# Second block of a two-block kernel: the queries' root mean square applied as the scale of the attention's exponential

## Chip, cores and metric
One core of a Trainium2 chip. The metric is device microseconds of one execution; the table below gives three runs of the kernel before and the span of the profiled execution.

## The reference, cut to what matters
The program runs two transformer blocks on 512 tokens of width 1024, in float32. The change is in the second block's attention. Sixteen meta tokens are put ahead of the 512; eight query heads and two key heads of 128 dimensions are made, normalised by their root mean square, multiplied by a learned weight per dimension and rotated:

```python
q = apply_axial_rope(rmsnorm(q, q_norm_g[l]), tabs)
k = apply_axial_rope(rmsnorm(k, k_norm_g[l]), tabs)
...
s = jnp.einsum('bqhgd,bkhd->bhgqk', qb, k) * scale
p = jax.nn.softmax(s, axis=-1)
return jnp.einsum('bhgqk,bkhd->bqhgd', p.astype(v.dtype), v)
```

The root mean square of a query row is one number for each token and head. The rotation is linear, and so are the scores; so the number may be applied to the rows of scores instead.

## The kernel before, in words
Heads lie transposed, dimensions on the 128 partitions and tokens in the free dimension: 512 tokens for queries (Qr, part of the buffer BG), 528 for keys (kT, part of M). The stage around the change is `p_middle`, `v_middle`, `s_middle` and `g_middle` (lines 3230 to 3260), one for each engine: PE, DVE, ACT and POOL. Each weaves jobs, which are Python generators, with a background stream, `p_second` and its kin (from line 2713): granules of 24 matmuls that project 128 columns of the second block (8 query heads, attention gates "a", the recurrence's inputs "x" and so on). `weave` (line 149) steps every live job once per round, in their order, and then the background stream twice, which is one granule. So the order of each engine's queue is fixed when the program is written; only semaphores decide the times.

The first weave has ten rope jobs, four at a time: heads 0 and 1 are keys, 2 to 9 queries. For head n:

- ACT squares the head into a buffer (line 2900).
- PE sums the squares over the partitions by a product with a matrix of ones (line 2879), 512 columns wide, so that every partition has the sum: tile "rs". Tiles of this stage take wide PSUM banks from the list `pairs`, first in, first out: 2, 4, 6.
- ACT takes the root out of PSUM (line 2904), which also frees the bank.
- DVE inverts it (line 2916) and multiplies head, learned weight and inverse (line 2919).
- PE multiplies by a constant matrix that swaps the halves of a rotation (line 2888): tile "ro".
- POOL multiplies the head by the cosines (`g_rope`, line 2941), DVE multiplies "ro" by the sines (line 2926), then adds (line 2929).

By the rounds, DVE's queue has: steps of heads 0 and 1 up to their adds, inverse and multiply of head 2, a granule's low half, steps of head 2, inverse of head 3, and so on; heads 4 and 5 stand ahead of the inverse of head 6 in the same way. PE's queue has: rotations 0 and 1, sum 3, a granule, rotation 2, a granule, rotation 3, sums 4 and 5, a granule, sum 6, a granule, rotations 4 and 5, sum 7, a granule, rotation 6.

Each granule's weights are split for accuracy: ACT copies the high part, DVE or POOL (in turn) takes the low one (L265 and L255 in the profile, which are helpers' lines; PE's matmuls are L271, transposes L275).

The second weave has eight attention heads, two at a time, four steps of 128 query rows each. A step: PE makes scores of 128 x 528 (`scores`, line 2957), DVE takes the negated maximum of each row (line 3013), ACT the exponential with that as bias, and its row sums (line 3066), DVE divides by the sum (lines 3018 and 3020), PE transposes, DVE copies out of PSUM (line 3027).

Of the kernel before, what the change touches and what calls it, by code (L numbers as in the profile page):

```python
# [13 lines left out]
ACT = mybir.ActivationFunctionType  # L14
AX = mybir.AxisListType
MUL, ADD, SUB, MAX, MIN = ALU.mult, ALU.add, ALU.subtract, ALU.max, ALU.min

P = 128
D = 1024
T = 512  # L20
NT = 4
# [27 lines left out]
BU, BQKV, BZ, BGA, BGB, NWC, N1G, N2G, QNG, KNG, CB2, LAM = 0, 8, 32, 40, 48, 56, 57, 65, 73, 74, 75, 83  # L49
# [120 lines left out]
def build(nc, a, cst_d, rope_d, out):  # L170
    ctx = ExitStack()
    with ctx:
# [27 lines left out]
        sm = sb("sm", [P, 640])  # L200
# [17 lines left out]
        ones = cst[:, C_ONE:C_ONE + P]  # L218
        rot = cst[:, C_ROT:C_ROT + P]
        eps5 = cst[:, C_EPS5:C_EPS5 + 1]  # L220
        eps6 = cst[:, C_EPS6:C_EPS6 + 1]

        def pcol(n):
            return pc[:, n:n + 1]
# [15 lines left out]
        p = Queue(None, sem("pe_end"))  # L240
        v = Queue(sem("dve_own"), sem("dve_end"))
        s = Queue(sem("act_own"), sem("act_end"))
        g = Queue(sem("pool_own"), sem("pool_end"))
# [10 lines left out]
        def tt(E, o, x, y, op):  # L254
            return E.e.tensor_tensor(o, x, y, op)  # L255

        def ts(E, o, x, s1, s2, op0, op1):
            return E.e.tensor_scalar(o, x, s1, s2, op0, op1) if op1 is not None else E.e.tensor_scalar(o, x, s1, None, op0)  # L258

        def stt(o, x, c, y, op0, op1):  # L260
            return v.e.scalar_tensor_tensor(out=o, in0=x, scalar=c, in1=y, op0=op0, op1=op1)  # L261

        def act(o, x, f, bias=0.0, scale=1.0, accum=None):
            if f == ACT.Copy:
                return s.e.activation(o, x, f, scale=scale)  # L265
            if accum is None:
                return s.e.activation(o, x, f, bias=bias, scale=scale)  # L267
            return s.e.activation(o, x, f, bias=bias, scale=scale, accum_out=accum)  # L268

        def mm(o, l, r, start=True, stop=True):  # L270
            return p.e.matmul(o, lhsT=l, rhs=r, start=start, stop=stop, skip_group_check=True)  # L271
# [105 lines left out]
        sd, rs = sm[:, 56:60], sm[:, 60:64]  # L377
# [2278 lines left out]
        def wide(t):  # L2656
            return t.at[:, 512 - HALF:512 + HALF]

        def halves(t, l, r):
            mm(t.at[:, 512 - HALF:512], l, r[:, 0:HALF])  # L2660
            return mm(t.at[:, 512:512 + HALF], l, r[:, HALF:NTK])
# [204 lines left out]
        def gran_of(n):  # L2866
            return at_gran[("k", n) if n < 2 else ("q", n - 2)]

        def p_rope(n, f, pairs):
            while f.out <= gran_of(n):  # L2870
                yield
            x, meta = HEADS[n]
            z = sqs[n % 4]
            yield
            b = pairs.pop(0)
            t = B.tile(("rs", n), b, wide=True)
            room(t)
            p.wait_ge(rsq_done, n + 1)
            (halves(t, ones, z) if meta else mm(t.at[:, 0:512], ones, z[:, 0:T])).then_inc(t.filled)
            pairs.append(b)  # L2880
            yield
            yield
            xx = x[:, 16:528] if meta else x
            b = pairs.pop(0)
            t = B.tile(("ro", n), b, wide=True)
            room(t)
            p.wait_ge(rn_done, n + 1)
            mm(t.at[:, 0:512], rot, xx).then_inc(t.filled)
            pairs.append(b)

        def s_rope(n, f):
            while f.out <= gran_of(n):
                yield
            x, meta = HEADS[n]
            size = NTK if meta else T
            z = sqs[n % 4][:, 0:size]
            s.wait_ge(*B[GRAN[gran_of(n)]].free())
            if n > 3:
                s.wait_ge(kq_done, n - 3)
            act(z, x, ACT.Square).then_inc(rsq_done)  # L2900
            yield
            t = B["rs", n]
            s.wait_ge(*t.full())
            act(z, wide(t) if meta else t.at[:, 0:512], ACT.Sqrt, scale=1.0 / P, bias=eps6).then_inc(t.drained)
            yield
            yield

        def v_rope(n, f):
            while f.out <= gran_of(n):
                yield  # L2910
            x, meta = HEADS[n]
            z = sqs[n % 4][:, 0:NTK if meta else T]
            yield
            yield
            v.wait_ge(*B["rs", n].free())
            v.e.reciprocal(z, z).then_inc(v.up())
            v.wait_ge(*v.now)
            v.wait_ge(qg_done, 1)
            stt(x, x, pcol(KNG) if meta else qg, z, MUL, MUL).then_inc(rn_done)
            yield  # L2920
            xx, z = x[:, 16:528] if meta else x, sqs[n % 4][:, 0:T]
            t = B["ro", n]
            v.wait_ge(*t.full())
            v.wait_ge(c_rp, 32)
            v.wait_ge(rn_done, n + 1)
            tt(v, z, t.at[:, 0:512], ropeS, MUL).then_inc(t.drained)
            v.wait_ge(*t.free())
            v.wait_ge(rc_done, n + 1)
            tt(v, xx, xx, z, ADD).then_inc(kq_done)

        def g_rope(n, f):
            while f.out <= gran_of(n):
                yield
            x, meta = HEADS[n]
            yield
            yield
            yield
            xx = x[:, 16:528] if meta else x
            g.wait_ge(*B["ro", n].full())
            g.wait_ge(c_rp, 32)  # L2940
            tt(g, xx, xx, ropeC, MUL).then_inc(rc_done)


# [61 lines left out]
        def v_attn(h, f):  # L3005
            j, mine = h % 2, []

            def largest(i):
                t, mxc = B["sc", h, i], mxs[:, 4 * (h % 4) + i:4 * (h % 4) + i + 1]
                mine.append(pbs[len(f.pb) % 3])  # L3010
                f.pb.append((h, i))
                v.wait_ge(*t.full())
                v.e.tensor_reduce(mxc, wide(t), AX.X, MAX, negate=True).then_inc(max_done[j])  # L3013

            def divided(i):
                smc = sms[:, 4 * (h % 4) + i:4 * (h % 4) + i + 1]
                v.wait_ge(exp_done[j], 4 * (h // 2) + i + 1)
                v.e.reciprocal(smc, smc).then_inc(v.up())
                v.wait_ge(*v.now)
                ts(v, mine[i], mine[i], smc, None, MUL, None).then_inc(prob_done[j])  # L3020

            def taken(i):
                u = B["pT", h, i]
                v.wait_ge(*u.full())
                if h > 1:
                    v.wait_ge(*B["ao", h - 2].full())
                v.e.tensor_copy(pts[j][:, 0:4, i * P:(i + 1) * P], four(u.at)).then_inc(u.drained)

            for i in range(NT + 1):
                if j:  # L3030
                    if i:
                        divided(i - 1)
                    yield
                if i < NT:
                    largest(i)
                if i:
                    taken(i - 1)
                yield
                if not j:
                    if i < NT:  # L3040
                        divided(i)
                    yield
            while f.out <= at_gran["a", h]:
                yield
            t = B["ao", h]
            v.wait_ge(*t.full())
            v.wait_ge(*B["a", h].free())
            tt(v, Kr[:, h, :], t.at, Kr[:, h, :], MUL).then_inc(t.drained)

        def s_attn(h, f):  # L3050
            j = h % 2
            for i in range(NT + 1):
                if j:
                    yield
                if i:
                    s.wait_ge(*B["pT", h, i - 1].full())
                    t = B["sc", h, i - 1]
                    act(pts[j][0:16, 4, (i - 1) * P:i * P], t.at[0:16, 896:1024], ACT.Copy).then_inc(t.drained)
                if i < NT:
                    col, c = 4 * (h % 4) + i, len(f.pb)  # L3060
                    pb = pbs[c % 3]
                    f.pb.append((h, i))
                    s.wait_ge(max_done[j], 4 * (h // 2) + i + 1)
                    if c > 2:
                        s.wait_ge(*B[("pT",) + f.pb[c - 3]].full())
                    act(pb, wide(B["sc", h, i]), ACT.Exp, bias=mxs[:, col:col + 1], accum=sms[:, col:col + 1]).then_inc(exp_done[j])
                yield
                if not j:
                    yield
            while f.out <= at_gran["a", h]:  # L3070
                yield
# [598 lines left out]
```

## Time and profile before

| | us |
|---|---|
| span of the profiled execution | 2192.2 |
| three runs | 2192.39, 2195.66, 2205.09 |
| median of them | 2195.66 |
| PE busy | 1996.9 (91%) |
| DVE busy | 954.4 (44%) |
| ACT busy | 655.9 (30%) |
| POOL busy | 434.3 (20%) |

The profiled execution's own time lies at its span, near the shortest run. Times in the profile count from the start of the span. PE's busy share says little of where time can be had; the chain that ended last, and the stretches in which PE stands idle, say more.

### The profile page before, as it was taken

The numbers are of one execution on the slowest core, as the hardware profiler recorded it, in microseconds if no ns is written. First come the engines' busy times: TensorE is split into PE (matmuls) and PEld (weight loads), VectorE is DVE, ScalarE is ACT, GpSimd is POOL, SyncE is SP. The second block draws the span as 40 slices with busy tenths as digits, with TensorE's granted clock in tenths as the row PEclk, the third lists the DMA queues.
The fourth block names the chain that finished last, engine by engine and source line by source line (L and its number), as shares of the span: only waits on it lengthen the run. The fifth ranks groups of instructions, "written<-read, shape, count | busy, mean of one in ns | idle before, by whom it ended". The sixth has DMA issues, their size and how long they took to land.

```text
span 2192.2 us, 22948 instructions
## 1 busy us (share of the span) xinstructions
PE 1996.9 (91%) x9520; PEld 1444.4 (66%) x9520; DVE 954.4 (44%) x1382; ACT 655.9 (30%) x981; POOL 434.3 (20%) x310
## 2 busy tenths in 40 slices
PE   7999989999999798888878889998879899999999
PEld 5887878888877643333333347677746687888787
DVE  7774475532536622101001154746635884222333
ACT  5554322323333111000000133352226753222221
POOL 5431231423325011111111022211002220000121
PEclk9998999999999899889889899999989899999999
DMA  5761433123243499999999953111111134232210
GB/s 172 257 159 39 96 67 69 39 77 64 59 150 135 194 378 413 404 407 408 406 409 412 386 200 115 39 49 49 53 44 39 39 125 154 87 105 92 101 58 39
DMA packets 97654, 361.02 MB, mean 165 GB/s; under 512 B 9850, under 2 KB 34588, under 8 KB 85256
## 3 DMA queue, kind: packets, MB, share of 16 engines
q1 hardware_dynamic: 86800, 335.14, 42.8%
q0 software_dynamic: 8240, 19.00, 2.5%
q10 hardware_dynamic: 2504, 5.35, 0.8%
q8 instruction: 78, 1.28, 0.2%
q14 instruction: 32, 0.26, 0.0%
HBM read 338.74 MB, written 29.10 MB: 168 GB/s over the span
## 4 chain that ended last, share of the span: by engine, by line
PE 78%; DVE 11%; issue 5%; ACT 5%; DMA 0%; POOL 0%; ACTq 0%; SPq 0%; DVEq 0%; POOLq 0%
PE ps L271 74%; PE ps L275 5%; DVE ST L255 2%; DVE H L261 1%; ACT ST L267 1%; ACT L267 1%; DVE WL L255 1%; DVE ST L992 1%; DVE BG L261 1%; ACT M L267 1%; DVE sm L3013 0%; DVE BG L255 0%; DVE ML L255 0%; ACT M L268 0%; DVE H L258 0%
## 5 line engine op out<-in xcount | busy, mean ns | idle before, releaser
L271 PE MATMUL ps<-W,BG 128*64 128x512 f32 x672 | 202.3, 645 | 32.0 <-issue 32.0
L271 PE MATMUL ps<-XH,WS 128*128 128x512 f32 x704 | 218.5, 392 | 0.0
L271 PE MATMUL ps<-HTH,WL 128*128 128x512 f32 x448 | 180.2, 402 | 0.0
L271 PEld LDWEIGHTS ps<-XH,WS 128*128 128x128 f32 x704 | 133.5, 190 | 27.8
L2183 DVE COPY BG<-ps 128x512 f32<-128x512 f32 x32 | 22.1, 692 | 295.3 <-PE ps L271 295.3
L265 ACT ACTIVATE BG<-ps 128x512 f32<-128x512 f32 x48 | 28.6, 595 | 380.1 <-PE ps L275 346.5
L271 PEld LDWEIGHTS ps<-W,BG 128*64 128x64 f32 x672 | 61.4, 148 | 122.3 <-issue 120.9
L271 PE MATMUL ps<-M,BG 128*64 128x512 f32 (+1 forms) x336 | 124.8, 558 | 17.4 <-issue 10.2
L271 PE MATMUL ps<-XL,WS 128*128 128x512 f32 x352 | 138.3, 393 | 1.8 <-DVE XL L255 1.8
L271 PE MATMUL ps<-X2H,GV 128*128 128x512 f32 (+1 forms) x512 | 129.9, 344 | 0.0
L271 PE MATMUL ps<-ST,BG 128*64 128x512 f32 (+2 forms) x304 | 106.9, 574 | 13.4 <-issue 13.4
L271 PE MATMUL ps<-WS,HH 128*128 128x512 f32 x352 | 109.6, 393 | 2.6 <-issue 2.6
L271 PEld LDWEIGHTS ps<-HTH,WL 128*128 128x128 f32 x448 | 87.7, 196 | 19.8
L271 PE MATMUL ps<-X2L,GV 128*128 128x512 f32 (+1 forms) x256 | 95.9, 375 | 4.4 <-DVE H L261 4.1
L271 PEld LDWEIGHTS ps<-X2H,GV 128*128 128x128 f32 x512 | 89.9, 193 | 13.8 <-issue 2.6
L255 POOL TENSOR_TENSOR WS<-W,WS 128x1024 fp32r<-128x1024 f32 x11 | 26.3, 2395 | 366.8 <-ACT WS L265 366.8
L261 DVE SCALAR_TENSOR_TENSOR BG<-ST,pc,BG 128x512 f32<-128x512 f32 x72 | 78.5, 1091 | 46.9 <-ACT BG L265 45.1
L271 PE MATMUL ps<-HT,BG 128*64 128x512 f32 x208 | 87.2, 643 | 9.5 <-issue 9.5
L255 DVE TENSOR_TENSOR BG<-ps,ST 128x512 f32<-128x512 f32 x22 | 15.2, 692 | 181.0 <-PE ps L271 181.0
L271 PE MATMUL ps<-U,BG 128*64 128x512 f32 x224 | 85.7, 632 | 7.5 <-issue 7.5
L275 PEld LDWEIGHTS ps<-cst,BG 64*128 64x128 f32 (+1 forms) x448 | 55.7, 194 | 55.9 <-issue 50.5
L267 ACT ACT_TABLE_LOAD x66 | 84.7, 1283 | 25.0 <-PE ps L271 19.6
(392 smaller groups left out, 4406.6 us busy)
## 6 DMA issues: line engine op xcount, KB each, us to landing
W<-in_w SPq DMA_DIRECT2D x42, 2048.0 KB, 26.8
W<-in_w_in SPq DMA_DIRECT2D x27, 2048.0 KB, 14.1
ST<-in_w SPq DMA_DIRECT2D x14, 2048.0 KB, 25.7
U<-in_w SPq DMA_DIRECT2D x14, 2048.0 KB, 27.1
M<-in_w SPq DMA_DIRECT2D x13, 2048.0 KB
HT<-in_w SPq DMA_DIRECT2D x13, 2048.0 KB, 27.7
W<-in_w_ffn_in SPq DMA_DIRECT2D x22, 1024.0 KB, 7.7
ypad<-BG SPq DMA_DIRECT2D x23, 512.0 KB, 15.1
```

The source lines that it names most:

```text
L255: return E.e.tensor_tensor(o, x, y, op)
L261: return v.e.scalar_tensor_tensor(out=o, in0=x, scalar=c, in1=y, op0=op0, op1=op1)
L265: return s.e.activation(o, x, f, scale=scale)
L267: return s.e.activation(o, x, f, bias=bias, scale=scale)
L271: return p.e.matmul(o, lhsT=l, rhs=r, start=start, stop=stop, skip_group_check=True)
L275: return p.e.transpose(o, x, ident[0:n, 0:n])
L992: v.e.tensor_reduce(o, z, AX.X, ADD, negate=True).then_inc(v.up())
L2183: v.e.tensor_copy(hs[j], t.at).then_inc(t.drained)
```

## The change
For query heads the sum of squares is made in another shape: four products with one column of ones, so that token rows lie on the partitions, 128 x 4 for a head. DVE copies them to `rq`, 32 columns for all heads. The root and the inverse are taken once, at the end of the stage. The learned weight is multiplied once into the rotation matrix and the cosines, behind the keys' rotations, which still use both as they were. In the attention each row maximum is multiplied by the row's number, which is also the exponential's scale. The keys stay as they are.

```diff
+        rq = sm[:, 544:576]
+        gained, rroot_done, q_scaled = (rn_done, 3), (rsq_done, 11), (kq_done, 11)
...
         def p_rope(n, f, pairs):
...
-            (halves(t, ones, z) if meta else mm(t.at[:, 0:512], ones, z[:, 0:T])).then_inc(t.filled)
+            if meta:
+                halves(t, ones, z).then_inc(t.filled)
+            else:
+                for i in range(NT):
+                    y = mm(t.at[:, i:i + 1], z[:, i * P:(i + 1) * P], ones[:, 0:1])
+                y.then_inc(t.filled)
...
-            p.wait_ge(rn_done, n + 1)
+            if meta:
+                p.wait_ge(rn_done, n + 1)
+            else:
+                p.wait_ge(*gained)
...
         def s_rope(n, f):
...
-            t = B["rs", n]
-            s.wait_ge(*t.full())
-            act(z, wide(t) if meta else t.at[:, 0:512], ACT.Sqrt, scale=1.0 / P, bias=eps6).then_inc(t.drained)
-            yield
-            yield
+            if meta:
+                t = B["rs", n]
+                s.wait_ge(*t.full())
+                act(z, wide(t), ACT.Sqrt, scale=1.0 / P, bias=eps6).then_inc(t.drained)
+            yield
+            yield
+            if n == 9:
+                for m in range(2, 10):
+                    s.wait_ge(*B["rs", m].free())
+                act(rq, rq, ACT.Sqrt, scale=1.0 / P, bias=eps6).then_inc(rsq_done)
...
         def v_rope(n, f):
...
-            v.wait_ge(*B["rs", n].free())
-            v.e.reciprocal(z, z).then_inc(v.up())
-            v.wait_ge(*v.now)
-            v.wait_ge(qg_done, 1)
-            stt(x, x, pcol(KNG) if meta else qg, z, MUL, MUL).then_inc(rn_done)
+            t = B["rs", n]
+            if meta:
+                v.wait_ge(*t.free())
+                v.e.reciprocal(z, z).then_inc(v.up())
+                v.wait_ge(*v.now)
+                stt(x, x, pcol(KNG), z, MUL, MUL).then_inc(rn_done)
+            else:
+                v.wait_ge(*t.full())
+                v.e.tensor_copy(rq[:, 4 * (n - 2):4 * (n - 1)], t.at[:, 0:4]).then_inc(t.drained)
             yield
...
             tt(v, xx, xx, z, ADD).then_inc(kq_done)
+            if n == 1:
+                v.wait_ge(*B["ro", 0].full())
+                v.wait_ge(qg_done, 1)
+                ts(v, rot, rot, qg, None, MUL, None).then_inc(v.up())
+                v.wait_ge(*v.now)
+                ts(v, ropeC, ropeC, qg, None, MUL, None).then_inc(rn_done)
+            if n == 9:
+                v.wait_ge(*rroot_done)
+                v.e.reciprocal(rq, rq).then_inc(kq_done)
...
         def g_rope(n, f):
...
+            if not meta:
+                g.wait_ge(*gained)
             tt(g, xx, xx, ropeC, MUL).then_inc(rc_done)
...
             def largest(i):
...
-                v.e.tensor_reduce(mxc, wide(t), AX.X, MAX, negate=True).then_inc(max_done[j])
+                v.e.tensor_reduce(mxc, wide(t), AX.X, MAX, negate=True).then_inc(v.up())
+                v.wait_ge(*v.now)
+                v.wait_ge(*q_scaled)
+                tt(v, mxc, mxc, rq[:, 4 * h + i:4 * h + i + 1], MUL).then_inc(max_done[j])
...
-                    act(pb, wide(B["sc", h, i]), ACT.Exp, bias=mxs[:, col:col + 1], accum=sms[:, col:col + 1]).then_inc(exp_done[j])
+                    act(pb, wide(B["sc", h, i]), ACT.Exp, bias=mxs[:, col:col + 1], scale=rq[:, 4 * h + i:4 * h + i + 1],
+                    accum=sms[:, col:col + 1]).then_inc(exp_done[j])
```

## Rows read from the trace of the kernel before

**Rows 1.** The chain that ended last, whole span, shares by engine.
```profile
PE 78%; DVE 11%; issue 5%; ACT 5%; DMA 0%; POOL 0%; ACTq 0%; SPq 0%; DVEq 0%; POOLq 0%
```

**Rows 2.** DVE groups, 1320 to 1445 us: busy us, mean ns, idle before.
```profile
L2916 DVE RECIPROCAL ST<-ST 128x512 f32<-128x512 f32 x8 | 26.8, 3344 | 0.0
...
L261 DVE SCALAR_TENSOR_TENSOR BG<-BG,sm,ST 128x512 f32<-128x512 f32 x8 | 7.0, 870 | 0.3
```

**Rows 3.** PE's timeline, first place: start us, duration us, idle before and releaser.
```profile
1354.65 1.88 PE L271 MATMUL ps<-M,cst 128*128 128x512 f32 x4
1356.36 1.02 PE L271 MATMUL ps<-ST,cst 128*128 128x512 f32 x2
...
1366.28 1.32 PE L271 MATMUL ps<-BG,cst 128*128 128x512 f32 x2 [3.32 <-DVE BG L261]
...
1370.39 0.66 PE L271 MATMUL ps<-X2H,GV 128*128 128x512 f32 x2
```

**Rows 4.** DVE's timeline, first place.
```profile
1359.44 2.64 DVE L255 TENSOR_TENSOR M<-M,ST 128x512 f32<-128x512 f32 x1
1362.01 3.34 DVE L2916 RECIPROCAL ST<-ST 128x512 f32<-128x512 f32 x1
```

**Rows 5.** PE's timeline, second place.
```profile
1388.93 1.88 PE L271 MATMUL ps<-BG,cst 128*128 128x512 f32 x4
...
1400.56 1.47 PE L271 MATMUL ps<-BG,cst 128*128 128x512 f32 x2 [3.32 <-DVE BG L261]
```

**Rows 6.** One stretch behind the first stall: busy by engine, granted clock, DMA.
```profile
1366.30:1370.40 4.10, 4.10 (x10) 2.77 (x11) 2.03 (x3) 0.00 (x0) 1.28 (x1) 0.59 0.00 0
```

**Rows 7.** The chain between 1430 and 1650 us, shares by line.
```profile
by line: PE ps L271 61.3%; PE ps L275 7.1%; DVE H L261 6.3%; DVE sm L3013 4.5%; ACT M L268 2.9%; DVE ST L3027 2.6%; DVE H L258 2.2%; DVE M L258 1.8%; issue 1.8%; ACT L267 1.7%; ACT ST L265 1.5%; ACT BG L267 1.4%; DVE GV L255 1.1%; DVE ST L2
```

**Rows 8.** DVE's timeline, second place: the add of head 5.
```profile
1393.73 2.64 DVE L255 TENSOR_TENSOR BG<-BG,ST 128x512 f32<-128x512 f32 x1
```

**Rows 9.** Small DVE groups of the whole span: busy us, mean ns, idle before.
```profile
L1188 DVE COPY sm<-ps 128x4 f32<-128x4 f32 x8 | 1.2, 154 | 1.7 <-PE ps L271 1.6
...
L258 DVE TENSOR_SCALAR M<-M,sm 128x528 f32<-128x528 f32 x32 | 17.3, 541 | 1.1
...
L255 DVE TENSOR_TENSOR sm<-sm 128x16 f32<-128x16 f32 x16 | 2.8, 175 | 0.5
```

**Rows 10.** PE's timeline in the first block, around one-column products.
```profile
525.00 1.15 PE L271 MATMUL ps<-sm,cst 32*128 32x128 f32 x8
526.08 1.05 PE L271 MATMUL ps<-cst,ST 128*128 128x1 f32 x8
527.06 1.84 PE L271 MATMUL ps<-sm,cst 32*128 32x128 f32 x8
528.83 1.87 PE L271 MATMUL ps<-cst,ST 128*128 128x1 f32 x8
530.56 0.77 PE L271 MATMUL ps<-HTL,WHS 128*128 128x512 f32 x1
...
534.12 0.43 PE L271 MATMUL ps<-HTH,WL 128*128 128x512 f32 x1
```

**Rows 11.** ACT's table loads in the page's groups.
```profile
L267 ACT ACT_TABLE_LOAD x66 | 84.7, 1283 | 25.0 <-PE ps L271 19.6
```

**Rows 12.** ACT groups of the whole span, two operands per partition and one.
```profile
L267 ACT ACTIVATE ST<-ps,pc 128x512 f32<-128x512 f32 x24 | 16.5, 687 | 56.8 <-PE ps L271 56.7
...
L267 ACT ACTIVATE HT<-ps,pc 128x512 f32<-128x512 f32 x4 | 3.1, 764 | 2.2 <-PE ps L275 2.2
```

**Rows 13.** Timeline of DVE and POOL in two stretches.
```profile
85.78 2.42 POOL L255 TENSOR_TENSOR WL<-W,WHU 128x1024 fp32r<-128x1024 f32 x1 [3.56 <-ACT WHU L265]
85.96 2.27 DVE L258 TENSOR_SCALAR sm<-sm 128x32 f32<-128x32 f32 x1
...
1485.15 0.70 DVE L3013 TENSOR_REDUCE sm<-ps 128x1 f32<-128x528 f32 x1
...
1485.55 2.34 POOL L255 TENSOR_TENSOR GV<-W,GV 128x1024 fp32r<-128x1024 f32 x1 [21.13 <-ACT GV L265]
```

More of the change, by code:

```diff
@@ L2924, in v_rope @@
             v.wait_ge(c_rp, 32)
-            v.wait_ge(rn_done, n + 1)
+            if meta:
+                v.wait_ge(rn_done, n + 1)
             tt(v, z, t.at[:, 0:512], ropeS, MUL).then_inc(t.drained)
```

## The prediction, written before the changed kernel was run
> **What bounds the kernel now.** I read the chain of waits first. TensorE (PE) holds 78% of it, VectorE (DVE) 11%, ScalarE (ACT) 5% [rows 1]. So an operation taken from DVE is worth something only where PE stood still for it. The change touches two stages: the normalisation and rotation of ten heads (about 1342 to 1430 us) and the attention (1430 to 1650 us).
>
> In the first stage the DVE groups show eight reciprocals of 512 columns at 3.34 us and eight gain multiplies at 0.87 us [rows 2], 33.7 us that the change takes away. PE's timeline shows what that costs now: after the rotations of heads 0 and 1 (1354.65), the sum of squares of head 3 (1356.36) and a granule of projection matmuls, PE stands 3.32 us until DVE has multiplied head 2 [rows 3]. DVE is late because reciprocal 2 stands in its queue behind the four rotation steps of heads 0 and 1 [rows 4]. The same comes back for head 6, from 1388.93 to 1400.56 [rows 5]. These are the stage's only stalls of weight. Each has a tail: from 1366.3 to 1370.4 the granted clock is 0.59, much of it at the lower of the two levels, 1.2 and 2.4 GHz [rows 6]. In those 4.11 us PE starts one full-width fp32 product and seven projection matmuls, normally 0.855 us (two take 1354.65 to 1356.36) and 7 x 0.2325 us; a granule is 24 of these, 5.58 us (1356.36 to the stall's start at 1362.96 is 6.60, less the 1.02 of the sum) [rows 3]. 4.11 less 2.48 is 1.63 us lost.
>
> In the attention, DVE's maximum (line 3013) has 4.5% of the chain between 1430 and 1650 us, 9.9 us, or 15 links of 0.62 to 0.72 us, of 32 maxima in all; ACT's exponential has 2.9%, 8 links of 0.79 us [rows 7].
>
> **The change, part by part.** *What goes.* Both stalls as they stand: after the change PE's rotation of heads 2 to 9 waits only for the gain having been folded in, once. Before, rotation 0 to rotation 2 took 11.63 us plus the tail of 1.63 after it: 13.26. For heads 4 to 6 it is the same 13.26.
>
> *The bank that is now freed late.* This decides the sign. The wide PSUM banks rotate as 2, 4, 6 over the sequence sums 0, 1, 2, rotations 0, 1, sum 3, rotations 2, 3, sums 4, 5, 6, rotations 4, 5, sum 7, and so on. So sum 3 takes the bank of sum 2, and sum 7 that of sum 6. Before, ACT's root drained those at once. Now DVE's copy drains them, and in DVE's order the copy of sum 2 stands where reciprocal 2 stood: behind both rotation steps of heads 0 and 1, and behind the two folds. Those steps need PE's rotations 0 and 1, so they can't come earlier. PE has issued the two rotations after 1.71 us and then waits at sum 3; behind it in PE's queue is a whole granule that used to hide this very time. The other sums that reuse a bank of a sum (4, 8) and the rotations have a granule in between, so they don't wait.
>
> How long: DVE's second add ends 7.43 us after rotation 0 starts (1359.44 + 2.64, less 1354.65) [rows 3, 4], and 7.44 us after rotation 4 (1393.73 + 2.64, less 1388.93) [rows 5, 8]. I take both as they are, POOL's work beside them included. At sum 3 the folds follow: 128 columns, between the 0.15 us of a 4-column copy and the 0.54 us of 528 columns (I take 0.23), and 512 columns, 0.5 us; then the copy, 0.15 us; PE starts about 0.1 us after DVE (1362.01 + 3.34 + 0.87 against 1366.28) [rows 2, 3, 4, 9]. So sum 3 starts 8.4 us after rotation 0, sum 7 starts 7.7 us after rotation 4. PE will have stood 6.7 and 6.0 us by then, and 3.32 us was enough to lower the clock.
>
> *Sums in the new form.* Four products of one column, eight pieces with their weight loads. The first block has the same form, 128x1: eight records, which are four products, took 0.98 us at full clock (526.08 to 527.06) and 1.73 us at the lower one (528.83 to 530.56); the eight dense matmuls behind took 3.56 us (530.56 to 534.12) instead of 8 x 0.2325, 1.70 us lost [rows 10]. After the change sum 3, its granule and the tail take 1.73 + 5.58 + 1.70 = 9.01 us. Place one: 8.4 + 9.0 = 17.4 against 13.26, **+4.2 us**. Place two: 7.7 + 9.0 = 16.7, **+3.4 us**. Without the lower clock each would be 2.5 us less; if POOL frees the adds 0.3 us earlier, 0.3 less. The other six sums cost 0.98 for 0.855: **+0.7 us**; were each at the lower clock with its tail, 2.5 each. For these single sums I take the full clock, as the group at 526.08 ran at it although small products from 525.00 on stood before it.
>
> The Trainium skill (TensorE: Matmul & The Clock Gate, section "A second HAM failure mode: psum-queue depth-cycling") says that frequent short pauses between groups of matmuls can make the clock swing between its levels. By that rule the six groups would cost 2.5 us each as well; it is the third rival below.
>
> *Costed at nothing.* Eight gain multiplies, reciprocals and ACT roots beyond the stalls: other engines had room. The one root of 32 columns on ACT, put among the sigmoids, brings up to two table loads of 1.28 us [rows 11] where the interleaved roots had brought some too; PE's granules of 5.58 us hide it. If that cover went, it would cost up to 2.9 us. DVE's last reciprocal, 32 columns, is a sixteenth of 3.34 us and stands before the first maximum, which waits for scores. The wait of POOL's cosine multiply on the folds ends before its rotation is there. No DMA is added or moved.
>
> *Attention.* Each maximum now waits for its own end and is followed by a 128x1 multiply: 0.175 us for 16 columns [rows 9] plus 0.03: 0.20 us for whoever waits. Bounds: 0.15 and 0.28. 15 links x 0.20 = **+3.0 us**. What is queued behind on DVE (PSUM copies, the division) slips too, but the chain doesn't pass through the other 17 maxima. Each exponential reads a second per-partition operand, the scale. Identity with two such operands took 0.764 us, functions with one 0.687 [rows 12]: 8 x 0.08 = **+0.6 us**. Were all 32 of both on the path: 9 us; were only the last five maxima (each step of the stretch from 1614 us hangs on one): 1 us.
>
> *A held multiply.* While POOL runs a two-input operation a DVE operation of 32 columns took 2.27 us, until POOL's 2.42 us was over [rows 13]. At 1485.15 a maximum runs while POOL's low half of a granule starts at 1485.55 [rows 13]; both hang on the same exponential before them, so they shift together, and the new multiply falls behind POOL's start. It would end near 1488.2 instead of 1486.3, and this maximum is a link of the chain: **+1.95 us** (0 to 2.2).
>
> **Sum.** 4.2 + 3.4 + 0.7 + 3.0 + 0.6 + 1.95 = 13.9 us. Against the profiled execution, 2192.2 us of span, that is 2206.1; the shortest of the three runs shown, 2192.39, is near that span, the median 2195.66 lies 3.5 above it. On the median: **2209.6 us**, 0.63% more. About 0.5% (11 us) is what a measurement of this kernel can tell from no change. The likeliest case's own range is 2206 to 2214.
>
> **The rivals.**
> *The gain comes as meant (other side).* One mechanism: DVE's copy of sums 2 and 6 frees the bank before PE reaches sums 3 and 7. It decides at 1.71 us after rotations 0 and 4; the copy would have to stand ahead of the rotation steps. Against it: DVE's order in the trace (reciprocal 2 begins at 1362.01, after both adds). Then 2 x (3.32 + 1.63) = 9.9 us go, and with 1.0 more for eight sums and 5.6 in the attention the sum is -3.3 and the time 2192.4, not slower. Chance 0.12.
> *The stall comes, the clock holds.* For it: no row has a pause of 6 us in this stage; against it, both shorter pauses of now lowered the clock. Then 2 x 2.5 us less: 2204.6, inside 0.5%. The same result comes if the attention's links have slack that I don't see. Chance 0.22.
> *The one-column groups lower the clock themselves.* Sums 4 and 5 follow each other, and 8 and 9: two microseconds of small products like the pair from 525.00 to 527.06, after which the clock was low [rows 10]. Two places x 2.5 us: 2214.6; all six sums: 2224.6. Against it: each group stands among dense matmuls. Chance 0.16. By the rule of the Trainium skill named above (TensorE: Matmul & The Clock Gate) it would be all six.
>
> **How the numbers follow.** The forecast has 0.50. Its cases, and the third rival, are mostly over 11 us: slower 0.60. The clock's case and the other side's are inside: 0.36. Faster by over 0.5% would need more than the 9.9 us of both stalls with the attention's cost hidden: 0.04. The range takes in the clock's rival with the attention at its lower bounds, the first of the third rival's prices, and some of the spread of the three runs: 2198 to 2217.
>
> **What would show it.** In the changed profile: PE idle 6 to 7 us before a 128x1 product twice, released by DVE's copy; a lower clock in the granules behind; no wait of a rotation for DVE; eight long DVE reciprocals gone (two stay for the keys); 32 multiplies of 128x1 on DVE, one of about 2 us; exponentials of 0.78 us. Wrong if those sums start within 2 us of the rotations, or if the stage from the first key's reciprocal to the first scores is shorter than 87 us.

## The result, and the profile after

| kernel | median | ratio to before | 95% interval |
|---|---|---|---|
| before | 2195.40 us (20 runs) | | |
| after | 2209.35 us (20 runs) | 1.0059 | 1.0048 to 1.0069 |

The change made the kernel slower by 0.6%, 13.95 us on the medians. One of the 20 runs of after took 4982.68 us; ratio and interval leave it out, and without it the median is 2209.32 us. The profiled execution of after took 2218.16 us (span 2216.3): its first sum of the keys already starts at 1351.41 us against 1340.89 before, 10.5 us later, ahead of everything that the change touches. Over all profiles of this study that start lies between 1339.7 and 1351.4 us. So lengths of stages are compared, between landmarks on the timelines, and never one profile's absolute time with another's:

| stage | before | after | difference | predicted |
|---|---|---|---|---|
| first stage: keys' first sum to first scores | 1340.89 to 1429.70 = 88.81 | 1351.41 to 1448.44 = 97.03 | +8.22 | +8.3 |
| attention: first scores to the start of the last gate multiply on DVE | to 1654.39 = 224.69 | to 1678.98 = 230.54 | +5.85 | +5.55 |
| from there to the end of the span | 537.8 | 537.3 | -0.5 | 0 |

**The first stage.** What PE waited for between 1320 and 1700 us, before (columns: us in total, times, longest):

```profile
PE ps L271 <- ACT ST L265: 7.3, 18, 0.8
PE ps L271 <- DVE BG L261: 6.6, 2, 3.3
```

The same view after:

```profile
PE ps L271 <- DVE sm L2939: 11.0, 2, 5.9
...
PE ps L271 <- ACT ST L265: 10.3, 18, 2.9
```

The two waits for DVE's gain multiply (L261) are gone, and two longer ones for DVE's copy of the sums (L2939) stand in their place. Where they stand, on PE's timeline of after (start us, duration us, then in brackets the idle time before and who ended it):

```profile
1365.20 1.88 PE L271 MATMUL ps<-M,cst 128*128 128x512 f32 x4
1372.93 1.87 PE L271 MATMUL ps<-cst,ST 128*128 128x1 f32 x8 [5.85 <-DVE sm L2939]
1374.66 0.77 PE L271 MATMUL ps<-X2L,GV 128*128 128x512 f32 x1
...
1383.06 1.02 PE L271 MATMUL ps<-BG,cst 128*128 128x512 f32 x2
...
1404.18 1.88 PE L271 MATMUL ps<-BG,cst 128*128 128x512 f32 x4
1411.19 1.70 PE L271 MATMUL ps<-cst,ST 128*128 128x1 f32 x8 [5.14 <-DVE sm L2939]
...
1420.92 1.02 PE L271 MATMUL ps<-BG,cst 128*128 128x512 f32 x2
```

The 128x1 products at 1372.93 and 1411.19 are sums 3 and 7: they start 7.73 and 7.01 us after rotations 0 and 4. Before, sum 3 followed the rotations at once and the pause came after the granule [rows 3, 5]. Rotations 2 and 6, at 1383.06 and 1420.92, now wait for nothing. The releaser, on DVE's timeline of after:

```profile
1369.97 2.11 DVE L255 TENSOR_TENSOR M<-M,ST 128x512 f32<-128x512 f32 x1
1372.01 0.27 DVE L258 TENSOR_SCALAR cst<-cst,sm 128x128 f32<-128x128 f32 x1
1372.32 0.49 DVE L258 TENSOR_SCALAR ST<-ST,sm 128x512 f32<-128x512 f32 x1
1372.72 0.15 DVE L2939 COPY sm<-ps 128x4 f32<-128x4 f32 x1
```

The copy of 0.15 us stands where the reciprocal of 3.34 us stood [rows 4], behind the second add and the two folds (L258, the learned weight into matrix and cosines). The stall leaves a tail. Windows of after (us, then busy time and instructions of PE, PEld, DVE, ACT, POOL, the granted clock, DMA share, GB/s):

```profile
1375.00:1381.00 6.00, 6.00 (x16) 4.63 (x16) 0.00 (x0) 0.00 (x0) 0.00 (x0) 0.53 0.00 0
1381.00:1391.00 10.00, 10.00 (x45) 7.58 (x43) 3.02 (x5) 3.85 (x7) 1.69 (x2) 1.00 0.00 0
...
1412.00:1418.40 6.40, 6.40 (x19) 5.20 (x19) 0.00 (x0) 0.00 (x0) 0.00 (x0) 0.51 0.00 0
```

PE is fully busy, but at 0.53 and 0.51 of the clock, that is nearly all of it at 1.2 GHz. In 6 us that costs nearly 3 us, where the shorter pauses of before cost 1.63 us [rows 6].

**The attention.** The multiply behind each maximum, in the groups of DVE after 1448 us (busy us, mean ns, idle before), and the place with the longest one, on the timeline of all engines:

```profile
L255 DVE TENSOR_TENSOR sm<-sm 128x1 f32<-128x1 f32 x32 | 7.7, 241 | 1.1
```

```profile
1505.05 0.70 DVE L3045 TENSOR_REDUCE sm<-ps 128x1 f32<-128x528 f32 x1
...
1505.44 2.33 POOL L255 TENSOR_TENSOR GV<-W,GV 128x1024 fp32r<-128x1024 f32 x1 [21.41 <-ACT GV L265]
1505.78 2.01 DVE L255 TENSOR_TENSOR sm<-sm 128x1 f32<-128x1 f32 x1
1507.83 0.79 ACT L268 ACTIVATE M<-ps,sm 128x528 f32<-128x528 f32 x1 [2.48 <-DVE sm L255]
...
1508.91 0.81 PE L271 MATMUL ps<-M,BG 128*128 128x264 f32 x1 [2.93 <-ACT ST L265]
```

Most of the 32 multiplies take 0.15 or 0.16 us; the one at 1505.78 ends with POOL's operation (1507.77), and the exponential and, behind it, PE wait for it. PE's pause is 2.93 us; it was 0.79 us at the same place before:

```profile
1486.88 1.16 PE L271 MATMUL ps<-M,BG 128*128 128x264 f32 x4 [0.79 <-ACT ST L265]
```

The 7.2 us behind the longer pause, in after, run at a clock of 0.66:

```profile
1508.90:1516.10 7.20, 6.90 (x33) 6.23 (x33) 2.83 (x6) 1.14 (x3) 0.00 (x0) 0.66 0.00 0
```

### The profile page after: what moved, and what is told of

It reads as the page before. It is cut to its first block, busy times and chain, and to the rows that moved or that the text cites. A ratio compares the mean times of both kernels' runs of the same rounds, so it can differ in the third digit from the quotient of the medians.

```text
span 2216.3 us, 23054 instructions
## 1 busy us (share of the span) xinstructions
PE 2007.7 (91%) x9568; PEld 1459.7 (66%) x9568; DVE 933.0 (42%) x1409; ACT 653.4 (29%) x974; POOL 434.6 (20%) x310
## 4 chain that ended last, share of the span: by engine, by line
PE 78%; DVE 11%; issue 5%; ACT 5%; DMA 0%; POOL 0%; ACTq 0%; SPq 0%; DVEq 0%; POOLq 0%
PE ps L271 74%; PE ps L275 4%; DVE ST L255 2%; DVE H L261 1%; ACT ST L267 1%; ACT L267 1%; DVE WL L255 1%; DVE BG L261 1%; DVE ST L992 1%; ACT M L267 1%; DVE BG L255 0%; DVE sm L3045 0%; ACT M L268 0%; DVE ML L255 0%; DVE H L258 0%
## 5 line engine op out<-in xcount | busy, mean ns | idle before, releaser
L261 DVE SCALAR_TENSOR_TENSOR BG<-ST,pc,BG 128x512 f32<-128x512 f32 x72 | 69.1, 959 | 54.2 <-ACT BG L265 52.3
```

## The experiments

Each theory of the prediction is a place in the code, so each can be taken away alone. Stage lengths in the table come from each kernel's profile by the landmarks above; medians and ratios are against runs of before on the same chip (median 2195.27 us for the first four, 2195.23 us for the others).

| kernel | median, us | ratio (95%) | first stage, us | attention, us |
|---|---|---|---|---|
| before | 2195.4 | | 88.81 | 224.69 |
| after | 2209.35 | 1.0059 (1.0048 to 1.0069) | 97.03 | 230.54 |
| first stage alone, copies late | 2202.16 | 1.0040 (1.0024 to 1.0056) | 95.66 | 226.26 |
| attention alone | 2201.55 | 1.0030 (1.0016 to 1.0044) | 89.25 | 232.27 |
| copies early | 2194.0 | 0.9989 (0.9977 to 1.0001) | 78.79 | 232.52 |
| copies early, no multiply | 2187.16 | 0.9966 (0.9954 to 0.9978) | 78.79 | 227.68 |
| copy of sum 2 alone early | 2201.21 | 1.0023 (1.0008 to 1.0038) | 87.22 | 232.99 |
| copies early, sums issued twice | 2204.68 | 1.0041 (1.0025 to 1.0056) | 90.62 | 231.43 |
| copies early, maximum in PSUM | 2188.68 | 0.9964 (0.9950 to 0.9978) | 78.79 | 226.22 |
| copies early, attention as before | 2184.44 | 0.9945 (0.9931 to 0.9959) | 78.79 | 224.54 |

### The copies one round earlier in DVE's order

```diff
             z = sqs[n % 4][:, 0:NTK if meta else T]
             yield
+            if not meta:
+                t = B["rs", n]
+                v.wait_ge(*t.full())
+                v.e.tensor_copy(rq[:, 4 * (n - 2):4 * (n - 1)], t.at[:, 0:4]).then_inc(t.drained)
             yield
...
-            else:
-                v.wait_ge(*t.full())
-                v.e.tensor_copy(rq[:, 4 * (n - 2):4 * (n - 1)], t.at[:, 0:4]).then_inc(t.drained)
```

> The changed kernel, with DVE's copy of each query head's four sums put one weave round earlier, ahead of the rotation steps of the two heads before it. Nothing of the computation is left out. Theory (the bank of sums 2 and 6 is freed too late, and that is what PE stands for): both stalls of the changed kernel go, and the two of the kernel before don't come back; the stage from the keys' first sum to the first scores falls from 97.0 us (88.8 before) to 78 to 80 us, no rotation or sum waits for DVE over 0.5 us, and the time is about 17 us under the changed kernel, 0.997 to 0.999 of the kernel before, as the attention keeps its 5.9 us. Rival (the one-column sums themselves, or a clock lowered by them, are what costs): the stage stays at 90 us or more with the copy early.

Median 2194.0 us, 15.4 us below after (some 17 expected) and not to be told from before. PE's and DVE's timelines of this kernel:

```profile
1356.48 1.88 PE L271 MATMUL ps<-M,cst 128*128 128x512 f32 x4
1358.19 0.95 PE L271 MATMUL ps<-cst,ST 128*128 128x1 f32 x8
...
1364.66 1.02 PE L271 MATMUL ps<-BG,cst 128*128 128x512 f32 x2
```

```profile
1353.97 0.15 DVE L2933 COPY sm<-ps 128x4 f32<-128x4 f32 x1
...
1361.28 2.17 DVE L255 TENSOR_TENSOR M<-M,ST 128x512 f32<-128x512 f32 x1
```

Sum 3 follows the rotations after 1.71 us, without a pause, because the copy (1353.97) is over before the rotations start. Rotation 0 to rotation 2 takes 8.18 us instead of 17.86. At place two it is 8.18 us (1385.78 to 1393.96) instead of 16.74. These two differences, 9.68 and 8.56, are 18.24 us, and the first stage is shorter by 97.03 less 78.79, 18.24 us: the two places are all of it. Between 1360 and 1400 us PE is busy all the time at full clock:

```profile
1360.00:1400.00 40.00, 40.00 (x182) 31.46 (x181) 19.60 (x23) 12.34 (x17) 14.50 (x9) 1.00 0.22 77
```

So the order of one 0.15 us copy decides the sign of the whole first stage: 8.2 us slower than before, or 10.0 us faster.

### The first stage alone, and the attention alone

The first stage alone (the attention is put back to that of before):

```diff
-                v.e.tensor_reduce(mxc, wide(t), AX.X, MAX, negate=True).then_inc(v.up())
-                v.wait_ge(*v.now)
-                v.wait_ge(*q_scaled)
-                tt(v, mxc, mxc, rq[:, 4 * h + i:4 * h + i + 1], MUL).then_inc(max_done[j])
+                v.e.tensor_reduce(mxc, wide(t), AX.X, MAX, negate=True).then_inc(max_done[j])
...
-                    act(pb, wide(B["sc", h, i]), ACT.Exp, bias=mxs[:, col:col + 1], scale=rq[:, 4 * h + i:4 * h + i + 1],
-                    accum=sms[:, col:col + 1]).then_inc(exp_done[j])
+                    act(pb, wide(B["sc", h, i]), ACT.Exp, bias=mxs[:, col:col + 1], accum=sms[:, col:col + 1]).then_inc(exp_done[j])
```

> The changed kernel with the attention of before: the multiply of each maximum and the exponential's scale are left out, so the queries' rows are not normalised. Theory (two separate costs): the first stage keeps 97.0 us, the attention goes back from 230.5 to 224.7 us, the time is 1.0037 of before, 8.2 us. Rival (the later stage is long because the earlier one shifted it against transfers and POOL): the attention stays above 229 us.

The attention alone is the kernel before with the same edit of the attention the other way round, and a column of ones as the factor:

```diff
+            v.e.memset(rq, 1.0).then_inc(ones_done)
...
+                v.wait_ge(ones_done, 1)
+                tt(v, mxc, mxc, rq[:, 4 * h + i:4 * h + i + 1], MUL).then_inc(max_done[j])
```

> The kernel before, with only the attention of the change: each maximum is multiplied by a column of ones and the same column is the exponential's scale; the result is the same function. Theory: first stage 88.8 us as before, attention 230.5 us: 5.9 us more, of which one multiply held by POOL for 2 us, near 1485 us, and the rest 15 or 16 links of 0.2 us and eight of 0.09. Rival (the links have slack and only the held multiply costs): attention 226.5 to 227.5 us.

Measured: 2202.16 and 2201.55 us, that is 6.9 and 6.3 us above before. The two add up to 13.2 of the change's 13.95 us, as independent parts would; each of the two is uncertain by some 3 us. The first rival falls (attention 226.26 us, not above 229), and the second by its number (232.27 us, not 226.5 to 227.5). Stages scatter by 1 to 2 us between profiles: the first stage is 95.66 us with the first stage alone and 97.03 us in after, the attention 232.27 and 230.54 us. The first of these lies behind the pauses. They are as long as in after (5.85 and 5.14 us), but from sum 3 to rotation 2 it took 9.19 us, 10.13 in after, and from sum 7 to rotation 6 9.29 us, 9.73 in after. Where the attention scatters, the last experiment shows.

### Only the copy of sum 2 early

```diff
-            if not meta:
+            if n == 2:
                 t = B["rs", n]
...
-            else:
+            elif n > 2:
```

(against the kernel with both copies early.)

> Only the copy of sum 2 is moved ahead of the rotation steps; the copy of sum 6 stays where the change puts it. Forecast's theory: the two places are independent and each costs what its own timeline shows. In the profile of the change rotation 0 to rotation 2 took 17.86 us, with the copies early 8.18 us: 9.7 us go at place one, nothing at place two (sum 7 still about 7.0 us after rotation 4, PE idle about 5 us). First stage 97.0 - 9.7 = 87.3 us, time 2209.4 - 9.7 = 2199.7 us. Rival (the lower clock of place two is carried over from place one): place two shrinks too, by the 3 us of its tail, first stage about 84 us, time about 2197 us.

The first stage took 87.22 us (87.3 expected). Place one is gone, place two stands as in after, at PE:

```profile
1385.49 1.88 PE L271 MATMUL ps<-BG,cst 128*128 128x512 f32 x4
1392.51 1.87 PE L271 MATMUL ps<-cst,ST 128*128 128x1 f32 x8 [5.13 <-DVE sm L2943]
...
1402.11 1.02 PE L271 MATMUL ps<-BG,cst 128*128 128x512 f32 x2
```

Sum 7 starts 7.02 us after rotation 4 and the distance to rotation 6 is 16.62 us, so the lower clock of place two isn't carried over from place one; that rival falls. The median, 2201.21 us, is 8.1 us below after's where 9.7 were expected, which is within its uncertainty of some 3 us; in its profile the attention also took 232.99 us, 2.4 more than after's.

### Every query sum issued twice

```diff
-                for i in range(NT):
+                for i in range(2 * NT):
+                    i %= NT
                     y = mm(t.at[:, i:i + 1], z[:, i * P:(i + 1) * P], ones[:, 0:1])
```

(in the kernel with the copies early.)

> The copies early, and each of the eight query sums is issued twice over (same result written twice). Theory that the one-column groups cost only their own time: 8 x 0.81 us (a single group at full clock in the profile of the change) = 6.5 us more than with the copies early alone: first stage 78.8 + 6.5 = 85.3 us, time 2194.0 + 6.5 = 2200.5 us, granted clock between 1360 and 1440 us at 0.97 or more. Rival (groups of one column lower the clock): sums 4, 5 and 8, 9 are then groups of 3.4 us; if the clock falls behind them, some 3 us more at each of the two places, first stage about 91 us, time about 2207 us, and the granted clock under 0.93 there.

The first stage took 90.62 us, not 85.3: here the rival was right. PE's timeline, where sums 4 and 5 follow each other, in this kernel (32 records) and below it in the kernel with the copies early and the attention as before (16 records):

```profile
1372.13 4.16 PE L271 MATMUL ps<-cst,ST 128*128 128x1 f32 x32
1376.15 0.77 PE L271 MATMUL ps<-X2L,GV 128*128 128x512 f32 x1
1376.72 1.05 PE L271 MATMUL ps<-X2H,GV 128*128 128x512 f32 x2
```

```profile
1372.03 1.84 PE L271 MATMUL ps<-cst,ST 128*128 128x1 f32 x16
1373.74 0.48 PE L271 MATMUL ps<-X2L,GV 128*128 128x512 f32 x1
1374.06 0.62 PE L271 MATMUL ps<-X2H,GV 128*128 128x512 f32 x2
```

The double group took 4.02 us instead of 1.71, so the clock fell already within it, and the two X2H matmuls behind it 0.85 us from start to start instead of 0.46. The windows of the kernel with the doubled sums show the granted clock:

```profile
1376.20:1380.00 3.80, 3.80 (x10) 3.03 (x10) 0.16 (x1) 0.00 (x0) 0.44 (x1) 0.50 0.00 0
...
1411.70:1416.00 4.30, 4.30 (x13) 3.43 (x13) 0.94 (x3) 0.00 (x0) 0.25 (x1) 0.60 0.00 0
```

PE did not pause for a moment here, and yet the clock was granted at its lower level behind both groups of one-column products. Over 1360 to 1440 us it was 0.94 on average, between the theory's 0.97 and the rival's 0.93. So the third rival's mechanism showed in this kernel; at the length that the sums have in the change it did not come, and the change paid nothing for it. Behind sums 4 and 5 of after (16 records in 1.70 us from 1390.36) the clock stayed full:

```profile
1390.30:1404.00 13.70, 13.70 (x73) 11.56 (x72) 4.99 (x5) 3.75 (x5) 3.68 (x2) 1.00 0.09 19
```

Of the 11.83 us that the doubling cost, 6.5 are the 32 added products at the price of the single groups; 5.3 are left, most of it around these two groups.

### No multiply

```diff
-                v.e.tensor_reduce(mxc, wide(t), AX.X, MAX, negate=True).then_inc(v.up())
-                v.wait_ge(*v.now)
-                v.wait_ge(*q_scaled)
-                tt(v, mxc, mxc, rq[:, 4 * h + i:4 * h + i + 1], MUL).then_inc(max_done[j])
+                v.e.tensor_reduce(mxc, wide(t), AX.X, MAX, negate=True).then_inc(max_done[j])
...
                     s.wait_ge(max_done[j], 4 * (h // 2) + i + 1)
+                    s.wait_ge(*q_scaled)
```

(in the kernel with the copies early; the exponential keeps its scale.)

> As the kernel with the copy early, and the maximum is not multiplied: the rows' shift in the exponential is the unscaled maximum, which a softmax takes out again. Theory: first stage 78 to 80 us, attention 225 to 226 us (exponentials 0.09 us longer remain), the time 0.995 to 0.997 of the kernel before and about 23 us under the changed one. Rival (the multiply's cost is only the 2 us for which POOL holds it): attention 228 us or more, no better than 0.998.

2187.16 us: 6.8 us less than with the multiply, and the attention 4.84 us shorter (232.52 to 227.68). The time is in the expected range and the rival's (0.998 or more) is not; the attention is 1.7 us longer than the 226 us expected, of which one slow group makes 1.55, as the last experiment shows.

### The maximum in PSUM

The multiply stays; the maximum is written to a free column of the score's own PSUM bank, so that the multiply reads one input from SBUF instead of two.

```diff
-                v.e.tensor_reduce(mxc, wide(t), AX.X, MAX, negate=True).then_inc(v.up())
+                top = t.at[:, 800:801]
+                v.e.tensor_reduce(top, wide(t), AX.X, MAX, negate=True).then_inc(v.up())
                 v.wait_ge(*v.now)
                 v.wait_ge(*q_scaled)
-                tt(v, mxc, mxc, rq[:, 4 * h + i:4 * h + i + 1], MUL).then_inc(max_done[j])
+                tt(v, mxc, top, rq[:, 4 * h + i:4 * h + i + 1], MUL).then_inc(max_done[j])
```

> The copies early, and the maximum is written to a free column of the score's own PSUM bank, so that the multiply behind it has one input in SBUF instead of two. Theory of the held multiply: a two-input operation of DVE with both inputs in SBUF stands until POOL's operation beside it is over; with one in PSUM it does not. The multiply of 2.0 us is gone (longest under 0.4 us), the others 0.15 to 0.25 us; attention stage 232.5 - 2.0 = 230.5 us, time 2194.0 - 2 = 2192 us. Rival (any DVE operation beside POOL's is held, or the write to PSUM takes longer to be seen): a multiply of about 2 us stays, or the 15 or 16 links grow by more than 0.1 us each; time 2194 to 2197 us.

2188.68 us, 5.3 us less than the same kernel with both inputs in SBUF; 0.36% faster than before and 0.94% than after (2188.68 / 2209.35). The same stretch of its timeline as shown above for after, and one line of its multiplies (shortest, median and longest, in ns):

```profile
1481.19 0.71 DVE L3047 TENSOR_REDUCE ps<-ps 128x1 f32<-128x528 f32 x1
...
1481.58 2.34 POOL L255 TENSOR_TENSOR GV<-W,GV 128x1024 fp32r<-128x1024 f32 x1 [21.42 <-ACT GV L265]
1481.93 0.16 DVE L255 TENSOR_TENSOR sm<-ps,sm 128x1 f32<-128x1 f32 x1
1482.13 0.79 ACT L268 ACTIVATE M<-ps,sm 128x528 f32<-128x528 f32 x1 [0.63 <-DVE sm L255]
...
1483.21 1.16 PE L271 MATMUL ps<-M,BG 128*128 128x264 f32 x4 [1.08 <-ACT ST L265]
```

```profile
L255 DVE TENSOR_TENSOR sm<-ps,sm x32: 157/157/159, 1426.6 to 1633.0; 128x1 f32<-128x1 f32 x32
```

The multiply starts 0.35 us after POOL's operation, as it did 0.34 us after it in after, and takes 0.16 us instead of 2.01. The multiply of 2.01 us stands in all five profiles in which both inputs lie in SBUF, and in this one no multiply is over 159 ns. So it was held by POOL's operation, and for this multiply the second input in SBUF decided. The Trainium skill (SBUF — State Buffer, section "SBUF: two separate sides") says that a VectorE operation with two SBUF inputs and a GpSimd operation that reads SBUF share a port pair that one of them holds for its whole length; the two durations agree with it. Two inputs are not needed for every hold: the operation of 2.27 us in [rows 13] adds a constant to one tensor in SBUF. Of the rest of the gain a part is the clock's, right behind the pause. The next group of scores follows 5.0 us behind the pause of 1.08 us here (1483.2 to 1488.2 at a clock of 1.00), and 6.4 us behind the pause of 2.93 us in the kernel with both inputs in SBUF:

```profile
1482.00:1488.30 6.30, 5.97 (x33) 5.30 (x33) 2.86 (x6) 1.15 (x3) 0.00 (x0) 0.77 0.00 0
```

The pause and this group make 3.3 of the 6.3 us by which the two attentions differ (232.52 and 226.22); the others are slower groups later in the stage. Against after the attention is 4.3 us shorter, and there the pause (1.9 us) and the group behind it (7.26 us in after, 4.96 here) are nearly all of it. The expectation counted the 2.0 us of the hold alone and was too small.

### The copies early, the attention as before

The copies early, and the attention without multiply and without scale; so this kernel, like the one with the first stage alone, leaves out the normalisation of the queries.

> The copies early, and the attention as before the change: no multiply, no scale of the exponential; so the queries' rows are not normalised anywhere. Theory: the first stage keeps its 78.8 us, the attention goes back to 224.7 to 226.3 us (before the change, and with the stage alone); time 2195.3 - 10.0 + 1 = 2186 us. The distance to the copies early without the multiply (2187.2 us, attention 227.7 us) is the price of the scale on the exponential: 8 links x 0.09 = 0.7 us by the forecast. Rival (the scale's price lies on many more than 8 exponentials): up to 32 x 0.09 = 2.9 us, time 2184.3 us.

2184.44 us: the first stage's gain alone, 10.8 us. The attention is that of before, 224.54 us. Against the kernel without the multiply (227.68 us; 2187.16 us) the scale alone costs 3.1 us in the profiles and 2.7 us in the medians, which looks like the rival's 2.9, not the forecast's 0.7. But the profiles don't show it as 32 links of 0.09. One group of scores (start to start) took 8.1 us in the kernel without the multiply, and 6.55 us here. The two windows, first with the scale, then without:

```profile
1492.70:1500.80 8.10, 6.39 (x33) 5.68 (x33) 4.07 (x7) 2.09 (x4) 2.37 (x1) 0.79 0.30 115
```

```profile
1495.20:1501.75 6.55, 4.84 (x34) 4.13 (x34) 4.04 (x7) 2.01 (x4) 1.16 (x1) 1.00 0.33 124
```

1.55 of the 3.1 us are this one dip of the clock. Nothing ties it to the scale: the same group took 6.56 us in after and with the copies early and 6.57 with the maximum in PSUM, all three with the scale, and 8.11 and 8.10 us with the attention alone and with the copy of sum 2 alone early. And the kernel with the first stage alone, whose attention is that of before, has such a dip at another group, 6.53 us where before took 4.96:

```profile
1493.70:1500.30 6.60, 6.19 (x34) 5.69 (x34) 2.71 (x6) 1.06 (x4) 1.05 (x1) 0.74 0.00 0
```

So dips of some 1.5 us come in one profile and not in another. Without this one 1.6 us are left for the scale, between the forecast's 0.7 and the rival's 2.9. By how much each exponential grew (703 to 792 ns) that would be 18 of the 32, but which of them PE waits for was not traced, and each of the two medians is uncertain by about 3 us.

## Why the prediction came out, and where its steps missed

**The sign and its cause: shown.** PE waited for DVE's copy of sums 2 and 6 at sums 3 and 7; with the copies early both waits and their tails went, and only they (18.24 of 18.24 us). The other side's rival named the point that decides, that the copy must be over within 1.71 us behind the rotations; put there, the stage gained 10.0 us, where this rival had 9.9 less 1.0 for the eight sums.

**Place one and place two: right sums, terms off against each other.** Rotation 0 to rotation 2 took 17.86 us (17.4 predicted), rotation 4 to rotation 6 16.74 (16.7). Sums 3 and 7 started 0.7 us earlier than predicted, mostly because the second adds took 2.11 us, not the 2.64 of before [rows 4, 8]: the step that took DVE's adds "as they are" was mis-sized. The granules behind lost more: place one took 10.13 us from sum 3 to rotation 2 and place two 9.73, against 9.01. The tail was taken from the first block, 1.70 us [rows 10]; behind these pauses of 5.85 and 5.14 us it was 2.82 us at place one (1374.66 to 1383.06 less 5.58). The sum itself, at the lower clock, took the predicted 1.73 us. The tail is no fixed price: behind the same pause of 5.85 us it was 0.94 us shorter in the kernel with the first stage alone. That both places came out within 0.5 us is luck in part.

**The other six sums: mis-sized.** +0.7 us predicted; the stage leaves 8.22 less 4.60 and 3.48, 0.14 us. A group between dense matmuls took 0.81 us from its start to the next matmul's (1397.73 to 1398.54), less than the 0.98 of the first block's row [rows 10], and about as much as the product that it replaced.

**The third rival (the groups lower the clock themselves)** did not come at the change's length: behind the 1.70 us of 16 records the granted clock stayed at 1.00. For the change, what the Trainium skill's rule would have made of the six groups (TensorE: Matmul & The Clock Gate, section "A second HAM failure mode: psum-queue depth-cycling") is not in the trace. Behind groups twice as long the clock did fall, without any pause. The second rival (the clock holds) is dead: 0.53 and 0.51 behind the stalls.

**The attention: right total, two wrong terms.** The links were to cost 3.0 us for the multiplies and 0.6 for the scale, the held multiply 1.95; together 5.55, measured 5.85. The kernel whose multiplies are never held has an attention 1.7 us longer than with none of it (226.22 to 224.54), for multiplies and scale together: the steps "15 links x 0.20" and "8 x 0.08", 3.6 us, came to about half of that in the profiles. That many links have slack is the likely reason, not a traced one. The held multiply was found at its place and with its 2.01 us, but its price stopped at the hold: PE's longer pause brought the lower clock again, and after's attention is 4.3 us longer than the one without a hold (230.54 to 226.22), in the kernel with the copies early 6.3 us. Two errors of opposite sign made the total, and luck its nearness: the same attention took 231.43 to 232.99 us in the four other profiles that have it, 6.7 to 8.3 us above before. Terms of one or two us are at the edge of what single profiles tell; the attention without any multiply, with a dip of 1.55 us in it, was longer (227.68 us) than that with 32 multiplies that are not held (226.22 us). On the medians the split is less sharp: 5.3 us for the hold, 4.2 for all the rest (2188.68 less 2184.44).

**Costed at nothing.** The eight reciprocals, multiplies and roots are gone and cost or gave nothing beyond the stalls. With the copies early PE waits for nothing in the whole first stage (busy 78.7 of 78.7 us), so the one root among the sigmoids is covered, as predicted.

## What to carry to other kernels

When the drain of a PSUM bank passes from one engine to another, its price is its place in the new engine's order and the next user of that bank, not its length: here a copy of 0.15 us cost 18 us where it stood and nothing one step earlier. A pause of TensorE on the path is priced with the slower stretch behind it, which here lasted 4 to 7 us and cost another 1.4 to 2.8 us. A tiny two-input operation on VectorE between two links of a chain is worth a try with one input in PSUM if GpSimd works beside it; here that took 2.01 us down to 0.16. And single profiles of this kernel differ by dips of some 1.5 us, so a term of that size needs more than one profile.

## What had not been expected of the hardware

- A run of one-column products lowered TensorE's granted clock with no pause at all: after 4.02 us of them (32 records) the clock was 0.50, after 1.70 us of them (16 records) it stayed at 1.00. The kernel before had the same at the small products of [rows 10]: PE was busy throughout, and the clock was 1.00 up to 527.06 us and 0.52 in the 7 us behind. The prediction had this as a rival of 0.16.
- A 128x1 multiply on VectorE with both inputs in SBUF took 2.01 us beside a GpSimd operation; the same multiply with one input in PSUM took 0.16 us.
- A one-column fp32 group of eight records took 0.81 us at full clock: hardly less than the one product of 512 columns that it replaced (0.855 us [rows 3]). Fewer columns bought no time on TensorE.
